# Top-k routing fed from PSUM for five blocks, with blocks placed by routing order

## The diff under test

In rounds 1, 4, 6, 9 and 11 (`TAKE_AT`) the scores are evicted from PSUM straight into SC instead of into SCS, and are neither stored to DRAM nor loaded back. As these are the blocks 0, 3, 5, 8 and 10, blocks change places: `PLACE` puts their rows in DRAM first, `BLOCK` finds the output rows again. The steps of a block's routing may only run in rounds after its scores were taken, in portions of 6, 12 and 6; all five routings end by round 14, and the fifth block's gates come in round 15. The casts of the rounds are spread over 14 rounds and reach 48; the two up to 50 are issued at unit 16 of the first gates. In the first gates the transposes of a block's indices come two units ahead of the block, and the load of XNP follows the first gate store. In the second stretch of gates the quads start at slot 36, not 24, and the routing before them at 22, not 16. The load of x in a round comes behind the store of XNT. The choice between VectorE and GpSimd for the product of the first one-hot rows (`by_pool`) is False for all units, so the same three instructions stay on VectorE.

```diff
@@ -25,8 +24,9 @@
 LOGG = [math.log(1.0 - 2.0 ** (-5.0 - h)) for h in range(4)]
 NP0 = 64
 CAST_PRE = 7
-CAST_OWN = 50
+CAST_OWN = 48
 CAST_GATES = 50
+CAST_ROUNDS = 14
 NBLK = 16
 PASSES = [4, 4, 4, 4]
 P = len(PASSES)
...
@@ -39,9 +39,11 @@
 AHEAD = 32
 EARLY = 4
 U_FROM = 8
-LOAD_AT = [1, 4, 6, 9, 11]
-EXP_AT = [5, 8, 11, 13, 16]
+TAKE_AT = [1, 4, 6, 9, 11]
+EXP_AT = [5, 8, 10, 13, 15]
 DECODE_AT = [5, 8, 10, 13, 15]
+BLOCK = [o - 1 for o in TAKE_AT] + [b for b in range(16) if b + 1 not in TAKE_AT]
+PLACE = [BLOCK.index(b) for b in range(16)]
 RECT = [(0, 1, 16, 0), (1, 1, 8, 16), (2, 2, 8, 24), (4, 4, 4, 40), (8, 8, 1, 56)]
 RSTART = [0, 16, 24, 32, 40, 44, 48, 52] + list(range(56, 64))
 
...
@@ -65,7 +67,7 @@
 
     p = pass_of(g // 32)
     if p == 1:
-        return 24 + (g - 32 * FIRST[1]) * 90 // (32 * PASSES[1])
+        return 36 + (g - 32 * FIRST[1]) * 80 // (32 * PASSES[1])
     return 128 * (p - 1) + 4 + (g - 32 * FIRST[p]) * 110 // (32 * PASSES[p])
 
 
...
@@ -74,7 +76,7 @@
     if b <= PASSES[0]:
         return -100
     if b in FIRST:
-        return 128 * (pass_of(b) - 2) + 4 + 110 - 5
+        return 128 * (pass_of(b) - 2) + 120
     return quad_slot(32 * b) - 5
 
 
...
@@ -82,7 +84,7 @@
     if b <= PASSES[0]:
         return -100
     if b - 1 in FIRST:
-        return max(AHEAD // 2, 128 * (pass_of(b) - 1 - (1 if b in FIRST else 0)))
+        return max(AHEAD // 2 + 6, 128 * (pass_of(b) - 1 - (1 if b in FIRST else 0)))
     return route_end(b - 1)
 
 
...
@@ -115,6 +117,21 @@
 def uses_before(k, p):
 
     return sum(1 for x in range(p) if PASSES[x] > k)
+
+
+def stored_scores(o):
+
+    return sum(1 for x in range(1, o) if x not in TAKE_AT)
+
+
+def by_pool(u):
+
+    return False
+
+
+def units_of(pool, n):
+
+    return sum(1 for u in range(n) if by_pool(u) == pool)
 
 
 def keys_in(o):
...
@@ -392,16 +410,17 @@
             def store_out(p, k):
                 b = FIRST[p] + k
                 e.wait_ge(t_out, b + 1)
-                e.dma_start(out=out_d[b * 128:(b + 1) * 128, :], in_=ACC[:, k, :]).then_inc(st_out[k], 16)
+                e.dma_start(out=out_d[BLOCK[b] * 128:(BLOCK[b] + 1) * 128, :], in_=ACC[:, k, :]).then_inc(st_out[k], 16)
 
             def store_gates(c):
                 e.wait_ge(g_ev, 8 * (c + 1))
                 e.dma_start(out=g_d[c], in_=GST[c % 2][:].rearrange("p i t -> p (i t)")).then_inc(st_g[c % 2], 16)
 
-            load_xnt(0)
             un = 0
             for c in range(4 * PASSES[0]):
                 store_gates(c)
+                if c == 0:
+                    load_xnt(0)
                 while un <= c + 1:
                     load_u(un)
                     un += 1
...
@@ -457,7 +476,12 @@
 
         def expert_pool(g, pcnt, casts):
 
-            casts_to(g, casts, CAST_GATES)
+            for u in range(EARLY, 8 * PASSES[0]):
+                if by_pool(u):
+                    g.wait_ge(oh_raw, units_of(True, u) + 1)
+                    g.tensor_tensor(out=OH2[u % 2][:], in0=OH2[u % 2][:], in1=tok(u, 2), op=ALU.mult).then_inc(ohp_ok, 1)
+                if u == 16:
+                    casts_to(g, casts, CAST_GATES)
             dec = iter(())
             for i in range(AHEAD // 2, NSL + 18):
                 for (pp, ss, o) in outs_finished(i - 2):
...
@@ -527,8 +552,8 @@
                 mm.then_inc(u_mm, 1)
 
             for u in range(EARLY, 8 * PASSES[0]):
-                if u % 8 == 0:
-                    transposes(t, u // 8)
+                if u % 8 == 6 and u < 8 * PASSES[0] - 8:
+                    transposes(t, u // 8 + 1)
                 for g in range(4 * u, 4 * u + 4):
                     quad(t, g)
                 if u >= U_FROM:
...
@@ -571,7 +596,7 @@
         def idx_evict(a, b):
             a.wait_ge(tr_mm, b + 1)
             if b >= 2:
-                a.wait_ge(oh_ok, 8 * (b - 1))
+                units_ready(a, 8 * (b - 1))
             a.activation(out=IDXT[b % 2][:], in_=PT[:, 0:384], func=AF.Copy).then_inc(idxt_ok, 1)
 
         def quad_evict(a, g):
...
@@ -624,24 +649,36 @@
                             a.activation(out=JD2[:], in_=ACC[:, k, :], func=AF.Square, scale=1.0 / 32, accum_out=ss3[:]).then_inc(t_ss, 1)
 
 
+        def tok(u, x):
+
+            c = x * 128 + (u % 8) * 16
+            return IDXT[(u // 8) % 2][:, c:c + 16].rearrange("p (a w) -> p a w", w=2).unsqueeze(2).to_broadcast([128, 8, 128, 2])
+
+        def units_ready(e, n):
+
+            for pool, done in ((False, oh_ok), (True, ohp_ok)):
+                if units_of(pool, n) > 0:
+                    e.wait_ge(done, units_of(pool, n))
+
         def unit(v, stp, u):
-            b, t0 = u // 8, (u % 8) * 16
+            b = u // 8
             if u % 8 == 0:
                 v.wait_ge(idxt_ok, b + 1)
             if u >= 2:
                 v.wait_ge(gm, 4 * (u - 1))
             io = IOT2[:].rearrange("p (i w) -> p i w", w=2).unsqueeze(1).to_broadcast([128, 8, 128, 2])
 
-            def tok(x):
-                return IDXT[b % 2][:, x * 128 + t0:x * 128 + t0 + 16].rearrange("p (a w) -> p a w", w=2).unsqueeze(2).to_broadcast(
-                    [128, 8, 128, 2])
-            v.tensor_tensor(out=OH2[u % 2][:], in0=io, in1=tok(1), op=ALU.is_equal).then_inc(dve_s, stp.one())
+            v.tensor_tensor(out=OH2[u % 2][:], in0=io, in1=tok(u, 1), op=ALU.is_equal).then_inc(dve_s, stp.one())
             made = stp.n
             yield
-            v.tensor_tensor(out=OH1[u % 2][:], in0=io, in1=tok(0), op=ALU.is_equal).then_inc(dve_s, stp.one())
+            if by_pool(u):
+                v.tensor_tensor(out=OH1[u % 2][:], in0=io, in1=tok(u, 0), op=ALU.is_equal).then_inc(oh_raw, 1)
+            else:
+                v.tensor_tensor(out=OH1[u % 2][:], in0=io, in1=tok(u, 0), op=ALU.is_equal).then_inc(dve_s, stp.one())
             yield
-            v.wait_ge(dve_s, made)
-            v.tensor_tensor(out=OH2[u % 2][:], in0=OH2[u % 2][:], in1=tok(2), op=ALU.mult).then_inc(oh_ok, 1)
+            if not by_pool(u):
+                v.wait_ge(dve_s, made)
+                v.tensor_tensor(out=OH2[u % 2][:], in0=OH2[u % 2][:], in1=tok(u, 2), op=ALU.mult).then_inc(oh_ok, 1)
             yield
 
         def expert_vector(v, stp):
...
@@ -715,8 +752,7 @@
 
 
         def load_scores(e, b):
-            if b >= 1:
-                e.wait_ge(r_done, b)
+            e.wait_ge(r_done, b)
             e.dma_start(out=SC[:], in_=sc_d[b]).then_inc(ld_sc, 16)
 
         def decode(g, pcnt, b):
...
@@ -754,7 +790,11 @@
             g.wait_ge(pool2_s, pcnt.n)
 
         def route(v, stp, b):
-            v.wait_ge(ld_sc, 16 * (b + 1))
+            if b < len(TAKE_AT):
+                v.wait_ge(s_eva, 2 * TAKE_AT[b])
+                v.wait_ge(s_evd, 2 * TAKE_AT[b])
+            else:
+                v.wait_ge(ld_sc, 16 * (b + 1 - len(TAKE_AT)))
             if b > 0:
                 v.wait_ge(r_done, b)
             for f in range(0, 16, 2):
...
@@ -871,11 +911,21 @@
 
             e.wait_ge(s_eva, 2 * NBLK)
             e.wait_ge(s_evd, 2 * NBLK)
-            e.wait_ge(st_sc, 16 * NBLK)
+            e.wait_ge(st_sc, 16 * stored_scores(NBLK + 1))
             for i in range(2):
                 e.wait_ge(st_xnt[i], 16 * (NBLK // 2))
             for i in range(4):
                 e.wait_ge(st_h1[i], 16 * (NBLK // 4))
+
+        def scores_to(e, o):
+
+            if o in TAKE_AT:
+                if o > TAKE_AT[0]:
+                    e.wait_ge(r_done, TAKE_AT.index(o))
+                return SC
+            if stored_scores(o) > 0:
+                e.wait_ge(st_sc, 16 * stored_scores(o))
+            return SCS
 
         def attention_sync(e):
             e.dma_start(out=g1t[:], in_=g1).then_inc(ld_g1, 16)
...
@@ -933,28 +983,18 @@
             for o in range(-1, NBLK + 1):
                 if 0 <= o and o + 2 < NBLK:
                     load_tab(NCH + o + 2)
+                b = o - 1
                 if o >= 1:
-                    b = o - 1
                     e.wait_ge(xadd, 2 * o)
-                    e.dma_start(out=h1_d[b * 128:(b + 1) * 128, :], in_=XT[b % 4][:]).then_inc(st_h1[b % 4], 16)
+                    e.dma_start(out=h1_d[PLACE[b] * 128:(PLACE[b] + 1) * 128, :], in_=XT[b % 4][:]).then_inc(st_h1[b % 4], 16)
+                    e.wait_ge(xnt_ok, o)
+                    e.dma_start(out=xnt_d[PLACE[b]], in_=XNT[b % 2][:].rearrange("p a b -> p (a b)")).then_inc(st_xnt[b % 2], 16)
                 if o >= 0 and o + 3 < NBLK:
                     load_x(NCH + o + 3)
-                if o >= 1:
-                    b = o - 1
-                    e.wait_ge(xnt_ok, o)
-                    e.dma_start(out=xnt_d[b], in_=XNT[b % 2][:].rearrange("p a b -> p (a b)")).then_inc(st_xnt[b % 2], 16)
-                for b in range(1, PASSES[0] + 1):
-                    if o == LOAD_AT[b]:
-                        e.wait_ge(st_sc, 16 * (b + 1))
-                        load_scores(e, b)
-                if o >= 1:
-                    b = o - 1
```

(54 more changed lines are left out.)

## The computation

```python
def reference(x, ...):                       # x: (4, 4096, 1024)
    h = x
    y = rms_norm(h, norm1_g)
    ...                                      # projection, retention heads, sliding-window heads
    h = h + jnp.matmul(mixed, w_out)
    h = h + peer(rms_norm(h, norm2_g), peer_wq, peer_subkeys, peer_u, peer_v)
    return rms_norm(h, final_g)

def peer(x, wq, subkeys, u_tab, v_tab):      # 8 heads, 128 x 128 = 16384 experts, top 16
    q = jnp.matmul(xt, wq).reshape(T, H, 2, 128)
    scores = jnp.einsum('thpc,hpkc->thpk', q, subkeys)
    half_s, half_i = lax.top_k(scores, K)
    cand_s = (half_s[:, :, 0, :, None] + half_s[:, :, 1, None, :]).reshape(T, H, K * K)
    top_s, pos = lax.top_k(cand_s, K)
    eidx = jnp.take_along_axis(cand_i, pos, axis=-1)
    gates = jax.nn.softmax(top_s, axis=-1)
    hcur = jnp.einsum('thkd,td->thk', u_tab[eidx], x)
    a = gates * jax.nn.gelu(hcur, approximate=False)
    return jnp.einsum('thk,thkd->td', a, v_tab[eidx])
```

## The kernel as it stood

| what | value |
|---|---|
| runs, us | 2948.86, 3031.89, 3242.56 |
| profiled execution, us | 2958.47 |
| its span on the slowest core (core 4), us | 2956.9 |
| PE / DVE / ACT / POOL busy, share of the span | 83% / 56% / 30% / 42% |
| mean granted TensorE clock, share of full speed | 0.928 |
| one one-hot unit on VectorE: L638, L641, L644, mean ns | 1393, 1566, 1538 |
| PE busy in 200-800 us, in 800-1000 us, in 2400-2957 us | 415.4 of 600, 116.7 of 200, 546.6 of 557 |
| DMA issues of scores: `scs<-SCS` x16, `SC<-scs` x16, us to landing | 13.9, 14.4 |

### One profiled run, no edit

One profiled execution on the slowest core, in us unless ns is written; L12 is line 12 of the kernel. 1 busy time (PEld: TensorE's weight loads), 2 busy tenths in 40 slices (PEclk: granted clock), 3 DMA queues, 4 the chain that ended last, 5 costly groups with the idle time before them and its releaser, 6 DMA issues.

```text
span 2956.9 us, 46757 instructions; the slowest of 8 cores (2919.0 to 2956.9 us)
## 1 busy us (share of the span) xinstructions
PE 2460.0 (83%) x13476; PEld 1207.8 (41%) x13701; DVE 1664.8 (56%) x4789; ACT 899.9 (30%) x1696; POOL 1253.6 (42%) x1137
## 2 busy tenths in 40 slices
PE   3676577767546787779998999999899899999998
PEld 2343233333223343334444444444444444444444
DVE  2346688888647596679187776627777420110111
ACT  2333233333235232234233333324233331211111
POOL 3453265545400063564536546633564533333332
PEclk9888788888769998899999999999999999999999
DMA  8899977796897789897677676678767676865662
GB/s 213 219 128 162 161 148 134 131 168 120 163 212 222 218 192 213 206 245 239 196 244 227 217 228 200 200 228 251 220 202 219 192 221 187 254 199 178 193 207 86
DMA packets 412757, 579.75 MB, mean 196 GB/s; under 512 B 14048, under 2 KB 282080, under 8 KB 400096
## 3 DMA queue, kind: packets, MB, share of 16 engines
q1 hardware_dynamic: 374256, 504.84, 55.5%
q0 software_dynamic: 38256, 71.91, 20.1%
HBM read 543.75 MB, written 171.97 MB: 242 GB/s over the span
## 4 chain that ended last, share of the span: by engine, by line
PE 56%; DMA 12%; POOL 11%; DVE 8%; issue 7%; SPq 3%; ACT 1%; DVEq 0%; POOLq 0%; ACTq 0%
PE pb L525 24%; PE pb L558 23%; DMA gates<-GST 4%; POOL DW L749 4%; PE pb L510 3%; PE pr L1304 2%; POOL DW L732 2%; SPq L363 2%; DMA SC<-scs 1%; PE pr L1112 1%; DMA VT<-uvb 1%; PE pr L1235 1%; POOL DW L739 1%; POOL AT L484 1%; SPq L354 1%
## 5 line engine op out<-in xcount | busy, mean ns | idle before, releaser
L484 POOL TENSOR_TENSOR AT<-AT,GT 128x512 bf16<-128x512 bf16 x480 | 614.1, 1282 | 1196.1 <-ACT AT L591 1194.3
L558 PE MATMUL pb<-VT,AT 128*128 128x512 bf16 x3927 | 949.8, 382 | 64.5 <-POOL AT L484 25.2
L525 PE MATMUL pb<-XNP,UT 128*128 128x512 bf16 x4096 | 990.0, 386 | 0.3 <-issue 0.3
L558 PEld LDWEIGHTS pb<-VT,AT 128*128 128x128 bf16 x4096 | 403.1, 99 | 550.4 <-issue 79.5
L657 DVE TENSOR_TENSOR ACC<-pb,ACC 128x512 f32<-128x512 f32 x256 | 175.9, 687 | 786.2 <-PE pb L558 744.3
L525 PEld LDWEIGHTS pb<-XNP,UT 128*128 128x128 bf16 x4096 | 391.4, 99 | 421.5 <-issue 25.8
L591 ACT ACTIVATE AT<-pb 128x512 bf16<-128x512 f32 x512 | 305.7, 597 | 845.8 <-PE pb L525 845.3
L582 ACT ACTIVATE GST<-pb 128x512 bf16<-128x512 f32 x512 | 291.0, 597 | 603.3 <-PE pb L510 511.8
L510 PE MATMUL pb<-OH 128*128 128x128 bf16 x2048 | 193.5, 227 | 137.9 <-ACT GST L582 76.5
L638 DVE TENSOR_TENSOR OH<-IOT,IDXT 128x2048 bf16<-128x2048 bf16 x128 | 178.3, 1393 | 172.5 <-ACT IDXT L575 102.1
L510 PEld LDWEIGHTS pb<-OH 128*128 128x128 bf16 x2048 | 150.8, 100 | 231.3 <-issue 157.9
(11 more groups left out here) (172 smaller groups left out, 2115.0 us busy)
## 6 DMA issues: line engine op xcount, KB each, us to landing
UT<-uvb SPq DMA_DIRECT2D x256, 512.0 KB, 7.3
VT<-uvb SPq DMA_DIRECT2D x64, 2048.0 KB, 14.4
uvb<-uv POOLq DMA_DIRECT2D x64, 1024.0 KB, 27.1
gates<-GST SPq DMA_DIRECT2D x64, 1024.0 KB, 8.6
GT<-gates SPq DMA_DIRECT2D x64, 1024.0 KB, 9.5
XT<-xs SPq DMA_DIRECT2D x32, 512.0 KB, 7.7
scs<-SCS SPq DMA_DIRECT2D x16, 1024.0 KB, 13.9
SC<-scs SPq DMA_DIRECT2D x16, 1024.0 KB, 14.4
```

The lines of the kernel that those rows point to most:

```text
L484: g.tensor_tensor(out=a_v, in0=a_v, in1=GT[gg % NG][:, 0:n // 32, (i % 8) * 32:(i % 8) * 32 + 32], op=ALU.mult).then_inc(a_ok, 1)
L525: mm = t.matmul(HB[i % 2][:, 0:n], lhsT=UT[k % NU][:, i % 2, kc * 128:(kc + 1) * 128], rhs=XNP[p % 2][:, 0:PASSES[p], kc * 128:(kc + 1) * ...
L558: mm = t.matmul(VB[out_n % 3][:], lhsT=AT[sv % 2][:, x, blk * 128:(blk + 1) * 128], rhs=VT[w % NV][:, x, :], start=(x == 0), stop=(x == 15))
```

## Measured

New time over old: 0.9892, so faster.

| | before | with the change |
|---|---|---|
| median of 6 runs each, us | 2992.93 (2948.86 to 3242.56) | 3042.49 (2917.94 to 3176.15) |
| ratio to before | | 0.9892, 95% interval 0.9861 to 0.9923 |

Some executions of either kernel, the profiled one with the change (3016.85 us) among them, are longer because the cores of one die or of both got a lower TensorE clock; the ratio leaves these out, and from that profile the first 2,400 us of cores 0 and 1 are used, whose clock was low only in the last pass. The other times are 2917.94 and 2922.36 us with the change and 2948.86 to 2953.98 us before. The change is worth about 31 us, or 1.1%.

A forecast was written before the change was run, and what follows sets the result against it. The last pass was taken as TensorE's, rounds as bound by engines' back and forth and loaded DMA, first gates by VectorE and stores. 12 + 20 + 12 + 6 = 50 us off about 2950 gave 2900 us, range 2865 to 2955.

The forecast's parts named there:

- Rounds: Rounds: five blocks of scores lose their 1 MB store and 1 MB load, most loads already hidden, routing lumpier; 12 us off.
- The way to the other side: Rounds with 24 routing steps and x behind the XNT store lengthen twelve rounds by 4 us each, leftover casts slow first pass: 2975 us.
- Gate stores: First gates: with no casts issued in the last rounds, two held to unit 16, XNP load behind the first store, 20 us back.
- Indices two units ahead: First gates: early transposes hide most of VectorE's 32.8 us wait for indices; only 12 us added, as both waits share one stretch.
- Slots of the second stretch: First pass: DMA stays near saturation, 0.97 at 1140 to 1180 us; the quads move away from it, 6 us off.
- The product of the one-hot rows: One-hot row product: it was VectorE's already, so nothing gained.
- the forecast's 4.5 us for a unit: First gates, 798 to 972 us: 28 units of 4.5 us make 126 us of VectorE, so nearly 50 us are waits.

## Looking back

### Why the prediction was only partly right

The forecast was 50 us off 2950, 2900 us in a range of 2865 to 2955; the change gave 31 us, and its lowest times are 2918 and 2922 us. The direction was right, and these times lie inside the range. The median of all six runs, 3042.49 us, lies outside: the range was set around the lowest of the three times before, although the other two already stood at 3031.89 and 3242.56 us. The 19 us that are missing lie in the first gates: 32 us were forecast there and nothing came, while the rounds gave 3 us and the later slots 10 us more than was said.

**The main cause of the gain.** It comes from two places, each shown by a run. The direct eviction of scores into the tile that the routing reads, with the new portions of the routing and all else as before, brought the last pass 14 us forward (2445.1 us for the start of the 384th row of experts, 2459.2 before; ratio 0.9959). The later slots of the second stretch of gates brought 16 us: with only these put back the 384th row began at 2443.9 us, against 2427.8 in a repeat of the whole change on the same chip, and the ratio was 0.9961 against 0.9918 in the repeat. The first gates, where most of the gain was expected, gave nothing: 188.8 us before, 188.5 after.

**Rounds, forecast 12 us, measured about 15: right in sum by luck, not in mechanism.** The forecast took the waits for reloaded scores as mostly hidden and put the price of lumpy routing at a little everywhere. In fact the rounds from the first to the fifth became 36 us shorter, with 37 us of such waits gone, and those from the fifth to the sixteenth grew by 20. Two of these grew by 28 us together: there the routing reached its 41st step one round too early, and VectorE stood 17 us for GpSimd's decode of the block before:

```profile
DVE HIF L827 <- POOL I2B L789: 33.5, 2, 17.1
```

So two errors of the forecast stood against each other, and their difference came out near its 12 us. With two steps less in each of the two rounds, the rounds from the fifth to the sixteenth took 407.2 us instead of 428.0, the last pass began 20 us earlier, and the kernel came to 0.9791 of before (0.9722 to 0.9860). So 20 us of gain were left lying there. The way to the other side that the forecast named, 4 us in each of twelve rounds, was wrong in shape: the cost sat in a dependence between two engines, not in the number of steps. Nor did the later load of x lengthen the rounds: from the first to the sixteenth they took 560.5 us with the old order of loads (and the casts of before) and 558.2 us with the new.

**Gate stores, forecast 20 us, measured 0 or less: this step failed.** The step was that stores of gates to DRAM would wait 20 us less, because "no casts issued in the last rounds, two held to unit 16" (casts are GpSimd's transfers that convert the expert tables to bfloat16, 1 MB written each). Nothing holds them: GpSimd has no work to wait for in that loop, so these two and the three that follow went out together at the start of the stretch.

```profile
777.35 4.49 POOL L1137 DMA_DIRECT2D uvb<-uv  x5 [18.00 <-DMA scs<-SCS]
```

The stretch lost no cast bytes by it: GpSimd's queue moved 5.1 MB there before, left over from the last rounds in part, and 5.2 MB with the change. ScalarE's wait for stores rose, from 35 to 46 us in the mean of the cores compared. That the casts are what the stores wait behind was right: with no cast in the stretch it took 148.7 us, 40 less. But even so only some 7 us reached the last pass, because the same five casts, issued in the first pass, cost 36 us there. The profile's DMA share with the change is 0.96 to 0.99 from 800 to 880 us in the first gates and 0.94 from 1120 to 1160 us in the first pass. The Trainium skill, in "Trainium Kernel Development and Optimization", Key Constraints, says that DMAs issued from the queues of SyncE, ScalarE and GpSimd run on the same 16 DMA engines and interleave; this trace agrees, as taking 5.2 MB of GpSimd's casts out of the stretch cut ScalarE's waits for SyncE's stores from 47.0 us on one core to 14.8 us at most on any core.

**Indices two units ahead, forecast 12 us, measured 12: right in size.** With the transposes alone put back to the head of each block, the first gates took 202.5 us, against 190.2 with them early, both beside the burst of casts. The gain does not show in the sum: with the transposes late and the casts and loads as before, the stretch took 188.2 us, so the moved casts (and the load of XNP, not told apart from them) took as much. What early transposes are worth beside the old casts was not measured.

**Slots of the second stretch, forecast 6 us, measured 16: under-sized.** The forecast looked at DMA. But before the 33rd row of experts the chain of waits ran on VectorE: it was busy for 45.8 of 59 us between the gelus of rows 32 and 33 with the old slots and for 25.3 of 43 with the new ones, where the chain runs on TensorE, and the sixteen rows behind took 64 us instead of 78.

**The product of the one-hot rows, forecast nothing: right.** VectorE did it before and after.

### What to carry to other kernels

When work is handed out in fixed portions between engines, look for the one portion that waits for another engine, and place the portions so that it falls behind that engine's work; here two steps too many in each of two rounds cost 20 us. A DMA that is "held back" in a program without a wait is not held back: look whether its engine has anything to wait for. Where DMA is full in two neighbouring stages, moving transfers from one to the other moves the time with them: here 40 us were gained in one stage and 36 lost in the next. Whether these casts would be cheaper in a stage with DMA to spare, no run tried. And count the bytes of a queue in a stage, not the transfers issued in it: here 5.1 MB became 5.2 MB although the last rounds in front of the stage issued none.

### What the hardware showed that was not expected

A one-hot row instruction on VectorE (128 x 2048, bfloat16) took 1.22 us in the first gates (mean of 87 from 790 to 960 us), where GpSimd computes nothing, and up to 5.08 us beside GpSimd's decode. VectorE's timeline of the kernel before, core 0:

```profile
757.74 3.38 DVE L638 TENSOR_TENSOR OH<-IOT,IDXT 128x2048 bf16<-128x2048 bf16 x1
...
767.29 1.21 DVE L638 TENSOR_TENSOR OH<-IOT,IDXT 128x2048 bf16<-128x2048 bf16 x1
768.42 5.08 DVE L641 TENSOR_TENSOR OH<-IOT,IDXT 128x2048 bf16<-128x2048 bf16 x1
```

and GpSimd's at that time:

```profile
756.00 4.05 POOL L732 TENSOR_TENSOR DW<-DW,D 128x2048 bf16<-128x2048 bf16 x1
...
767.35 5.07 POOL L739 TENSOR_TENSOR DW<-DW,HIF 128x2048 bf16<-128x2048 bf16 x1
```

The two engines take turns here. GpSimd's instruction at 756.00 us took 4.05 us; VectorE's, begun at 757.74 us while it ran, ended 1.07 us after it. At 767.29 us VectorE began 0.06 us before GpSimd and took its usual 1.21 us, and now GpSimd's instruction of the same form took 5.07 us. VectorE's next one, begun while that ran, ended 1.08 us after it. The Trainium skill, in "Advanced Engine Details and Errata", VectorE Performance Modes, says that VectorE's second port to SBUF is shared with GpSimd, so that GpSimd's instructions and VectorE's two-port ones interfere or block each other; these rows agree in that one engine's instruction held up the other's, though no run here varied it or shows which ports the instructions used.

It also means that the forecast's 4.5 us for a unit of three such instructions, the mean over the whole kernel, was too much for the first gates: 28 units of 3 x 1.22 us are 102 us of VectorE, not 126, so that stretch held about 70 us of waiting, not 50.
